# Moving the lower-part subtractions of split weights from VectorE to GpSimd in a two-block transformer kernel

### What does this kernel compute?

```python
def reference(x, w_in, ..., final_g_2):
    x = first_block(x, w_in, ...)      # hybrid_mixer, layer_norm, sq_relu_mlp, layer_norm
    return second_block(x, mem_2, ...)

def first_block(...):
    mix = hybrid_mixer(x, w_in[l], ...)                 # 7 projections of 1024x1024, then w_a, w_pool, w_out
    x = layer_norm(DEEPNORM_ALPHA * x + mix, ln1_g[l], ln1_b[l])
    x = layer_norm(DEEPNORM_ALPHA * x + sq_relu_mlp(x, w_up[l], w_down[l]), ln2_g[l], ln2_b[l])

def second_block(...):
    proj = rmsnorm(x, norm_mix_g[l]) @ w_in[l]          # q, k, v, gu, gv, gate_a, gate_b
    merged = jax.nn.sigmoid(gate_a) * y_a + jax.nn.sigmoid(gate_b) * y_b
    x = x + merged @ w_out[l]
    x = x + memory_cross_attention(h, m, w_q, w_kv, w_o)
    x = x + peer_ffn(h, w_q, subkeys, w_down, w_up)
    return rmsnorm(x, final_g)

def peer_ffn(...):
    a = jax.nn.gelu(jnp.einsum("td,thkd->thk", xc, w_down[e]))
    return jnp.einsum("thk,thkd->td", g * a, w_up[e])
```

### What does the change do?

The subtraction `raw - w_hi` of every half block moves from VectorE's program to GpSimd's, but for the first half of block 0. GpSimd runs them in order of blocks, each as soon as ScalarE has written that half of `w_hi`, in two loops with the masking of `WS` between them. All `ahead_low` calls go. The load of the first layer norm's gain and bias is waited for, and they are applied, ahead of the up loop on VectorE and not behind it. ScalarE's upper part of block 36 comes one transposed chunk later.

```diff
@@ ScalarE
             for j in range(4):
                 hi_turned("memT", j, opB, "memg")
-                ahead(35 + min(j, 1))
+                ahead(35 + j // 2)
@@ VectorE
-            def low_half(w, ready, h):
-
-                ks = slice(4 * h, 4 * h + 4)
-                dve.wait_ge(hi_ready, ready)
-                dve.tensor_tensor(w_lo[w][:, ks, :], raw[w][:, ks, :], w_hi[w][:, ks, :],
-                                  ALU.subtract).then_inc(lo_ready, 1)
-
-            low_to = [0]
-
-            def ahead_low(b):
-
-                while low_to[0] < min(b, BLOCK["pq"] - 1):
-                    low_to[0] += 1
-                    for h in range(2):
-                        low_half(low_to[0] % 4, half_end(low_to[0], h), h)
-
...
-                low_half(0, h + 1, h)
+                if h == 0:
+                    dve.wait_ge(hi_ready, 1)
+                    dve.tensor_tensor(w_lo[0][:, ks, :], raw[0][:, ks, :], w_hi[0][:, ks, :],
+                                      ALU.subtract).then_inc(lo_ready, 1)
             st.do(dve.memset(PT[:, :, :, :], 0.0))
-            ahead_low(1)
...
-            ahead_low(28)
             for g in range(4):
                 lo_of(g, PV[:, 2 * g:2 * g + 2, :], opB, "pooled")
-            ahead_low(29)
...
-            ahead_low(BLOCK["up"] + 2)
+            dve.wait_ge(rows_in, 16)
+            gain_and_bias(x_res)
 
             with st.loop(0, 4, 4) as i:
                 for s in range(4):
-                    b = BLOCK["up"] + s + 3
-                    for h in range(2):
-                        low_half(b % 4, i * 8 + half_end(b, h), h)
                     dve.wait_ge(split_hi, i * 4 + (SPLIT["h"] + s + 1))
                     dve.wait_ge(split_lo, i * 4 + (SPLIT["h"] + s))
                     st.then(dve.tensor_tensor(RQ[:, s % 2], RL[:, s % 2], RL[:, s % 2], ALU.mult))
                     cs = bass.ds(i * 8 + 2 * s, 2)
                     dve.tensor_tensor(HT[1][:, cs, :], RQ[:, s % 2], HT[0][:, cs, :], ALU.subtract
                                       ).then_inc(split_lo, 1)
-            low_to[0] += 16
-            dve.wait_ge(rows_in, 16)
-            gain_and_bias(x_res)
-            ahead_low(BLOCK["down"] + 5)
             dve.wait_ge(x_res, 2)
             norm("down", 2)
...
@@ GpSimd
+            def lower_part(s, ready, first=False):
+                for h in (1,) if first else (0, 1):
+                    if first:
+                        pool.wait_ge(lo_ready, 1)
+                    ks = slice(4 * h, 4 * h + 4)
+                    pool.wait_ge(hi_ready, ready + h)
+                    pool.tensor_tensor(w_lo[s][:, ks, :], raw[s][:, ks, :], w_hi[s][:, ks, :],
+                                       ALU.subtract).then_inc(lo_ready, 1)
+
+            cut = BLOCK["ga2"] // 4 + 1
+            for b in range(4):
+                lower_part(b, half_end(b, 0), b == 0)
+            with pool.Fori(1, cut) as i:
+                for s in range(4):
+                    lower_part(s, i * 8 + half_end(s, 0))
+
             pool.wait_ge(gml_in, 64)
             pool.affine_select(out=WS[:, :, :], in_=WS[:, :, :], compare_op=ALU.is_ge, fill=0.0, base=0,
                                pattern=[[0, 8], [1, P]], channel_multiplier=-1).then_inc(ws_masked, 1)
+            with pool.Fori(cut, BLOCK["pq"] // 4) as i:
+                for s in range(4):
+                    lower_part(s, i * 8 + half_end(s, 0))
+            for b in range(BLOCK["pq"] // 4 * 4, BLOCK["pq"]):
+                lower_part(b % 4, half_end(b, 0))
```

More of the change, by code:

```diff
@@ L1391, in _ @@
             for j in range(4):
-                ahead_low(2 + j)
                 wait_drained(dve, "f", j)
@@ L1399, in _ @@
             ins.then_inc(f_ready, 1)
-            ahead_low(6)
             dve.wait_ge(logf_ready, 1)
@@ L1414, in _ @@
             ins.then_inc(g_ready, 1)
-            ahead_low(7)
             st.then(dve.tensor_scalar(FK[:, :, :], FK[:, :, :], -1.0, 1.0, ALU.mult, ALU.add))
@@ L1421, in _ @@
                               ALU.subtract).then_inc(kd_ready, 1)
-            ahead_low(8)
             dve.wait_ge(eg_ready, 1)
@@ L1425, in _ @@
                                   EG[:, :, :].rearrange("p h (c s) -> p h c s", s=CH)[:, :, :, CH - 1]))
-            ahead_low(9)
             wait_stage(dve, "q", 4)
@@ L1431, in _ @@
             dve.tensor_tensor(KI[:, :, :], KI[:, :, :], FK[:, :, :], ALU.mult).then_inc(hg_ready, 1)
-            ahead_low(10)
             dve.wait_ge(ke_exp, 1)
@@ L1447, in _ @@
                                         decay(1, q), ALU.mult))
-            ahead_low(11)
             dve.tensor_copy(pairs(KE2[:, :, :])[:, :, :, 1, :].rearrange("p h c s -> p (h c) s"),
@@ L1452, in _ @@
             for j in range(4):
-                if j == 2:
-                    ahead_low(13)
                 values(j)
-            ahead_low(14)
             st.then(dve.memset(SD[:, :, :], 0.0))
@@ L1469, in _ @@
             for j in range(4):
-                if j % 2 == 0:
-                    ahead_low(16 + j // 2)
                 masked("sc", j, cm)
             for j in range(4):
-                if j % 2 == 0:
-                    ahead_low(18 + j // 2)
                 wait_aux(dve, "sc", j)
@@ L1489, in state @@
                 par = c % 2
-                ahead_low(20 + c)
                 for half in range(2):
@@ L1542, in _ @@
             state(6)
-            ahead_low(27)
             dve.wait_ge(sq_done, 1)
@@ L1585, in _ @@
             pool_out(1)
-            ahead_low(30)
             normed(0)
@@ L1596, in _ @@
             pool_out(3)
-            ahead_low(31)
             dve.wait_ge(mem_sq, 1)
@@ L1615, in _ @@
                 lo_of(j, AM[:, j], opA, "m")
-                if j < 3:
-                    ahead_low(32 + j)
             lo_turned("mem", "memT", 0, opB, "memg")
-            ahead_low(35)
             lo_turned("mem", "memT", 1, opB, "memg")
-            ahead_low(36)
             def norm(stage, n):
@@ L1628, in norm @@
                         lo_turned("mem", "memT", 3, opB, "memg")
-                        ahead_low(38)
-                    if stage == "down" and j % 2 == 0:
-                        ahead_low(BLOCK["down"] + (9 if j == 0 else 17))
                     g, m = j // 2, j % 2
@@ L1721, in rms_across @@
                                   ).then_inc(rms_z, 1)
-                if name == "h3T":
-                    ahead_low(BLOCK["xq"])
                 for j in range(4):
                     lo_turned(name[:2], name, j, op, gain)
-            ahead_low(BLOCK["q2"])
             rms_across(1, "h2T", "mixg", opC)
-            ahead_low(BLOCK["q2"] + 1)
             cos, sin = (C(n).rearrange("p (a t) -> p a t", a=1).broadcast_to([P, 2, T])
@@ L1734, in _ @@
                 for j in range(2):
-                    ahead_low(BLOCK[stage] + j + 2)
                     pb = group(dve, stage, j)
@@ L1763, in att_weights @@
                                   ).then_inc(att_p, 1)
-            ahead_low(BLOCK["gu"] + 1)
             att_softmax(0)
             dve.engine_nop().then_inc(quad_read, 1)
-            ahead_low(BLOCK["gv"])
             att_weights(0)
-            ahead_low(BLOCK["gv"] + 1)
             dve.wait_ge(att_t, 1)
             dve.engine_nop().then_inc(quad_read, 1)
-            ahead_low(BLOCK["ga2"])
             att_softmax(1)
-            ahead_low(BLOCK["ga2"] + 1)
             att_weights(1)
-            ahead_low(BLOCK["ga2"] + 2)
             def att_out(a):
@@ L1794, in _ @@
                                          in1=GR[:, :], op0=ALU.mult, op1=ALU.mult).then_inc(gv_n, 1)
-            ahead_low(BLOCK["gb2"] + 1)
             att_out(1)
-            ahead_low(BLOCK["gb2"] + 2)
             for n in range(2):
-                ahead_low(BLOCK["gb2"] + 3 + n)
                 pa = batch(dve, "z", n)
@@ L1812, in _ @@
                 lo_of(n, zb, GM, "gm")
-            ahead_low(BLOCK["ma"] + 1)
             wait_stage(dve, "gb2", 4)
             for j in range(4):
-                if j % 2 == 0:
-                    ahead_low(BLOCK["gm"] + j // 2)
                 pb = group(dve, "ma", j)
@@ L1829, in _ @@
                 lo_of(j, AM[:, j], opC, "m2")
-                if j:
-                    ahead_low(BLOCK["wo2"] + j - 1)
             def residual(stage):
@@ L1839, in residual @@
                     dve.engine_nop().then_inc(x_new, 1)
-                    if stage == "wo2" and j == 1:
-                        ahead_low(BLOCK["xkb"])
             residual("wo2")
             rms_across(2, "h3T", "xag", opB)
-            ahead_low(BLOCK["xo"])
             for n in range(2):
@@ L1860, in _ @@
                     "p (a b) -> p a b", b=1).broadcast_to([P, 4, T]), ALU.mult).then_inc(att_p, 1)
-            ahead_low(BLOCK["xo"] + 1)
             for n in range(2):
```

### Where does the old version spend its time?

How to read it: one execution, slowest core, us unless ns; L and a number is a source line. 1 busy time by engine, 2 the same in 40 slices (tenths; PEclk the granted TensorE clock), 3 DMA queues, 4 the chain that set the end, 5 groups by cost and what they waited for, 6 DMA issues and landing times.

```text
span 1390.7 us, 16925 instructions
## 1 busy us (share of the span) xinstructions
PE 1216.9 (88%) x6220; PEld 881.7 (63%) x6220; DVE 926.1 (67%) x1802; ACT 513.8 (37%) x937; POOL 294.8 (21%) x261
## 2 busy tenths in 40 slices
PE   7999999999999999998887888899777778677775
PEld 7999998899988899997774444443223323222332
DVE  6765658776655675466456866678777767777655
ACT  4843235455533536536332322223212222221312
POOL 0000000000000000000005444355534445444430
PEclk9999999999999999999898999999999999999999
DMA  7553245545555554445259999999999999999994
GB/s 269 182 182 122 95 151 206 178 153 184 182 215 196 197 182 151 154 152 182 93 222 417 418 422 418 420 419 419 421 419 421 419 420 419 421 419 421 419 420 195
DMA packets 55641, 396.20 MB, mean 285 GB/s; under 512 B 6288, under 2 KB 6288, under 8 KB 8208
## 3 DMA queue, kind: packets, MB, share of 16 engines
q0 software_dynamic: 36864, 268.45, 46.6%
q1 hardware_dynamic: 17136, 119.43, 24.0%
q10 hardware_dynamic: 1568, 7.34, 1.4%
HBM read 394.15 MB, written 1.05 MB: 284 GB/s over the span
## 4 chain that ended last, share of the span: by engine, by line
PE 56%; DMA 24%; DVE 11%; ACT 6%; issue 2%; POOL 0%; DVEq 0%; SPq 0%; ACTq 0%
PE ps L497 25%; DMA R<-experts,IDX 24%; PE ps L565 12%; PE ps L924 9%; DVE JUNK L1960 3%; PE ps L546 3%; PE ps L509 2%; DVE w_lo L1356 1%; ACT DIAG L1264 1%; PE ps L672 1%; ACT w_hi L955 1%; PE ps L660 1%; ACT L1249 1%; ACT L1256 1%; PE ps L598 1%
## 5 line engine op out<-in xcount | busy, mean ns | idle before, releaser
L924 PE MATMUL ps<-R,DIAG 128*128 128x512 f32 x1020 | 478.6, 615 | 130.6 <-ACT DIAG L1264 130.2
L924 PEld LDWEIGHTS ps<-R,DIAG 128*128 128x128 f32 x1020 | 188.9, 193 | 411.4 <-ACT DIAG L1264 216.1
L2105 POOL DMA_INDIRECT R<-experts,IDX x256 | 293.6, 1147 | 575.5 <-PE ps L924 300.0
L1960 DVE CUSTOM_DVE_ANT_0 JUNK<-R,XN 128x1024 f32<-128x1024 f32 x256 | 313.3, 1224 | 119.8 <-DMA R<-experts,IDX 117.0
L1356 DVE TENSOR_TENSOR w_lo<-raw,w_hi 128x1024 fp32r<-128x1024 f32 x206 | 242.1, 1219 | 94.0 <-ACT w_hi L955 90.8
L955 ACT ACTIVATE w_hi<-raw 128x1024 fp32r<-128x1024 f32 x206 | 206.0, 1051 | 81.2 <-DMA raw<-weights 78.8
L497 PE MATMUL ps<-opC_lo,w_hi 128*128 128x256 f32 x544 | 155.5, 286 | 5.8 <-DVE opC_lo L1326 2.4
L497 PE MATMUL ps<-opC_hi,w_hi 128*128 128x256 f32 x544 | 154.6, 284 | 0.0
L497 PE MATMUL ps<-opC_hi,w_lo 128*128 128x256 f32 x544 | 154.6, 284 | 0.0
L1264 ACT ACTIVATE DIAG<-con,coef 128x128 f32<-128x128 f32 x255 | 88.6, 394 | 122.5 <-DVE coef L1970 121.9
L1256 ACT ACTIVATE act_d<-dots 128x2 f32<-128x2 f32 (+1 forms) x130 | 26.4, 203 | 286.9 <-DVE dots L1960 286.8
(11 more groups left out here) (330 smaller groups left out, 1664.6 us busy)
## 6 DMA issues: line engine op xcount, KB each, us to landing
raw<-weights SPq DMA_DIRECT2D x106, 1024.0 KB, 4.8
PQW<-weights SPq DMA_DIRECT2D x4, 1024.0 KB, 9.4
R<-experts,IDX POOLq DMA_INDIRECT x256, 31.5
LNR<-rows ACTq DMA_DIRECT2D x3, 1024.0 KB, 7.3
XF<-xT SPq DMA_DIRECT2D x2, 512.0 KB, 6.0
raw<-weights SPq DMA_DIRECT2D x2, 512.0 KB, 6.6
MEM<-mem ACTq DMA_DIRECT2D x1, 1024.0 KB, 7.6
XR<-x ACTq DMA_DIRECT2D x1, 1024.0 KB, 5.0
```

The costliest lines, as they stand in the source:

```text
L924: mm = pe.matmul(psum[:, 4 + 2 * m + n, :], DIAG[:, k, :], rows_[:, D + n * 512:D + (n + 1) * 512], start=(it % 8 == 0 and k == 0), stop=True,
L1960: dve.tensor_tensor_reduce(out=JUNK[:, :], in0=rows_[:, 0:D], in1=XN[:, it // 8, :], scale=1.0, scalar=0.0, op0=ALU.mult, op1=ALU.add, acc ...
L2105: pool.indirect_dma_start(out=R[u][:, :], out_offset=None, in_=experts, in_offset=bass.IndirectOffsetOnAxis(ap=IDX[:, it, k:k + 1], axis=0 ...
```

### How long did it take before?

| | before |
|---|---|
| time, median of 3 runs | 1392.28 us (1390.93 to 1392.48) |
| time of the profiled execution | 1392.48 us |
| its span | 1390.7 us |
| TensorE matmul busy | 1216.9 us (88%) |
| VectorE busy | 926.1 us (67%) |
| ScalarE busy | 513.8 us (37%) |
| GpSimd busy | 294.8 us (21%) |
| mean granted TensorE clock | 0.979 of full speed |

### What was expected?

TensorE was taken to set the pace until 690 us. Off VectorE -16 us, longer waits for lower parts +6, contention +3: -7 us, 1385 us, range 1371 to 1406 us.

### Faster or slower?

New time over old: 1.0061, so slower.

The changed kernel took 1400.55 us (median, 1399.87 to 1401.05) against 1392.2 us before, a ratio of 1.0061 with a 95% interval of 1.0046 to 1.0077: slower by 0.6%. The profiled execution has a span of 1399.6 us.

A forecast was written before the change was run, and what follows sets the result against it.

The forecast's parts named there:

- Contention counted as 3 us: Up loop: VectorE's operations with two inputs in SBUF may hold GpSimd up; 4.4 + 1.4 = 5.8 of 5.87 us, 3 us allowed.
- The gain counted as 16 us: Chain that ended last: subtractions leaving VectorE hold 1.4%, 19.5 us; about 3 us at the start stays, some 16 us can go.
- Waiting 1 us longer for a late lower part, 6 us: Where ScalarE's upper part comes late, TensorE waits 1.0 us longer for the lower; some six pairs of halves, 6 us.
- The rate of GpSimd: Each half block: GpSimd's subtraction estimated at 2.2 us, under the 2.7 us needed to keep up with TensorE.
- The rival for a slower kernel: Up and down stages: a half costs 3.2 us on GpSimd, losing 24 us, 1404 us in all; chance of slower 0.38.

### Why was the prediction wrong?

**The main cause.** The kernel became 8.4 us slower (1400.55 against 1392.2 us), because GpSimd's subtractions and VectorE's own instructions make each other wait, and some of these stand in chains that TensorE waits for. With the subtractions replaced by fills with zero of about the same length, 2.46 us, that read nothing, the kernel took 1384.2 us. So this contention costs 16.3 us (15.2 us if each kernel is held against the time of the kernel before in its own series), more than the 7 us that the freed VectorE gives. 5.3 us of it went when blocks 1 to 11 were subtracted on VectorE again (1395.23 us), and 7.9 us more when blocks 37 to 39, which meet the first layer norm, followed (1387.29 us, faster than the 1391.02 us of the kernel before in that series). The last 3 us lie between the down projection and the first gathered rows.

**Contention counted as 3 us: the step that failed.** The prediction saw that VectorE's operations with two inputs in SBUF may clash with GpSimd, but it charged this in one direction and one place: as VectorE holding up GpSimd in the up loop, where 4.4 + 1.4 us had to fit in a block of 5.87 us. There it did fit. This row of the kernel after covers both loops (us, then busy us of TensorE, its weight loads, VectorE, ScalarE, GpSimd):

```profile
298.00:476.00 178.00, 178.00 (x1133) 163.01 (x1132) 65.02 (x41) 80.17 (x94) 154.60 (x62) 0.99 0.53 189
```

GpSimd was busy 154.6 of 178 us and TensorE lost nothing. The larger charge, which the sum left out, falls on VectorE: 150 us more busy time for the same work, wherever one of its instructions meets a subtraction of 2.4 us. It counts where VectorE is the path, above all in the first layer norm, where TensorE has run dry: the way from the out to the down projection became 6.7 us longer. In the front, up to the end of the i projection, 5.7 us were lost in both directions. VectorE's slowed gate and scan brought ScalarE's upper parts 4 us late, and then three multiplications of VectorE (2.29 us each before, 3.06, 4.46 and 4.45 us after) and three subtractions of GpSimd (4.42 to 4.43 us) held each other up. The kinds were too few as well: the gate's operation `FK` and the layer norm's `rst`, a line of two numbers per partition, take one tensor from SBUF, and went from 0.41 to 2.44 us and from 0.17 to 1.65 us.

The Trainium skill states the mechanism (SBUF — State Buffer, "Who interferes with whom"): a VectorE instruction with two SBUF inputs contends with a GpSimd instruction that reads SBUF, not with one that only writes it, one in a two-port mode contends with either, and the later one is blocked until the first ends. This case's runs agree on all three: `HT_lo`, the up loop's subtraction with two inputs in SBUF, took 2.64 us beside GpSimd's subtractions and 0.69 us beside fills, `FK`, with one, took 0.91 us even beside back-to-back fills against 0.41 us in the kernel before, and `rst` ended 0.02 us after a subtraction did. That `FK` runs in such a mode no row states outright.

**The gain counted as 16 us: mis-sized, it was 7 us.** It was read as the share of the subtractions on the chain that ended last, 1.4% or 19.5 us, less the start. But a chain followed back passes through whatever ended last, and TensorE was working beside it. Two rows of the kernel before (us, then busy us of TensorE, its weight loads, VectorE, ScalarE, GpSimd):

```profile
205.00:230.00 25.00, 23.34 (x172) 20.69 (x172) 22.60 (x36) 15.22 (x23) 0.00 (x0) 1.00 0.59 223
0.00:700.00 700.00, 671.46 (x4864) 632.37 (x4864) 443.68 (x560) 333.47 (x451) 1.29 (x5) 0.99 0.49 173
```

In the first of these stretches stood three of the chain's pairs of subtractions, 2.27 us each, yet TensorE was idle for only 1.7 of the 25 us. Up to 700 us it was idle for 28.5 us, of which 10 are the start, so a gain of 16 us asked for nearly all of the rest. With the subtractions gone from VectorE and no reads on GpSimd the kernel took 1385.41 us (one run, a fill of 0.96 us for each half block) and 1384.2 us (fills of 2.46 us), 5.6 and 6.8 us less than before.

**Waiting 1 us longer for a late lower part, 6 us: not seen.** The longer lower part by itself cost nothing: fills of 2.46 and of 0.96 us gave 1384.2 and 1385.41 us. TensorE did wait 5.1 us for GpSimd after the change, in the i projection. But 4.1 us of that came from the three subtractions that took 4.4 us beside VectorE's multiplications, and 1.0 us from an upper part that ScalarE wrote late. With the fills of 2.46 us both are gone.

**The rate of GpSimd: close.** The estimate from rows was 2.2 us per half against a limit of 2.7 us; the median was 2.41 us, the mean 2.56 us. The Trainium skill (GPSIMD Engine Reference, section 3.1) has 4497 ns for 2048 elements, as an estimate 2.25 us for 1024. That is 7% less than the median here.

**The rival for a slower kernel** had the direction and nearly the time, 1404 us, but not the place, so the nearness is luck. It had TensorE starve in the up and down loops because a half takes 3.2 us on GpSimd. The loops kept their pace, the down projection with 87.08 us before and after. Halves of over 3.2 us that TensorE waited for came in the i projection.

**The smaller parts of the change,** the gain and bias of the layer norm ahead of the up loop and ScalarE's order for block 36, were not run by themselves. All four experiments kept them and three were faster than before, so they can't be what cost the 8.4 us. What they add to the gain of 7 us, or take from it, is not shown.

### What carries over to other kernels?

Before moving elementwise work from VectorE to GpSimd, price it twice: its own length on GpSimd, and what it adds to every VectorE instruction that meets it (here 150 us for 518 us of subtractions). Where both engines have long instructions, GpSimd's grow too. Then look where VectorE is the path. Work moved beside a long matmul loop was free; the same work beside a layer norm or a scan cost more than the move gained, and giving those two stretches back to VectorE, with GpSimd idle, turned 0.6% slower into 0.2% faster. And do not take a group's share of the chain for what its removal gives (here 16 us against 7): look beside each of its pieces whether the bottleneck engine was idle.

### What did the runs show of the hardware?

- A VectorE instruction on 128x2 numbers took 1.65 instead of 0.17 us beside a GpSimd subtraction and ended 0.02 us after it: here the wait went by what was left of GpSimd's instruction, not by the size of VectorE's. An addition with one operand in PSUM and one in SBUF (`S<-SD,ps`) took 0.69 us in all runs, beside subtractions too.
- The blocking goes the other way too: a subtraction of 2.41 us by the median took up to 4.43 us beside a VectorE multiplication that alone took 2.29 us.
- A GpSimd fill of 128x1024 float32 took 0.96 us.
